# Half of the cached latent tiles gathered channel-outermost from a second copy of the cache, in a decoder step on eight cores

## The diff under test

Chunks 3, 4, 5 and 6 (tiles 24 to 55) get their latents a second time, from `cache_cols`, a copy of the cache laid out with the channel outermost: one row of 256 floats for each page and channel. For each such chunk GpSimd issues eight more indirect gathers, one a page, each of 128 rows of 1 KB, into one of two `columns` slots. ScalarE and VectorE make c_hi and c_lo from that slot in SBUF, with a strided view, in place of the transposed latents in PSUM; TensorE makes only the rotary transpose of every fourth such tile. The latents in rows are still gathered for the later weighted sum. The row numbers of the pages are made by one VectorE operation. The slots share SBUF with xT0, xT1 and x_hi, so the first two xT loads and the first x_hi wait for the last such tile.

```diff
+PAGES = CHUNK // PAGE
+SUBS = PAGE // PER
+BY_COLUMN = (3, 4, 5, 6)
+column_slot = lambda c: (BY_COLUMN.index(c) % 2, 16 * PAGES * (BY_COLUMN.index(c) // 2 + 1))
+by_column = lambda t: t // PER in BY_COLUMN
+turns = lambda t: sum(1 for u in range(t + 1) if not by_column(u) or u % BATCH == 0)
...
+    columns = Area(nc, x_at, o.at).place("columns", [P, 2, PAGES, 2, P])
...
+    columns_of = lambda t: columns[:, column_slot(t // PER)[0], :, :, t % PER * SUBS:(t % PER + 1) * SUBS].rearrange("p g c s -> p c g s")
+    turned_of = lambda t: bank(t % 2)[:, 0:2 * P].rearrange("p (c g s) -> p c g s", c=2, s=SUBS)
+    by_page = lambda x: x.rearrange("p c (g s) -> p c g s", s=SUBS)
+    latents_of = lambda t: columns_of(t) if by_column(t) else turned_of(t)
...
+        sp.wait_ge(s["lo_done"], (BY_COLUMN[-1] + 1) * PER)
         for i in range(2):
             sp.dma_start(xT[i][:], io["xT"][i]).then_inc(xT_in[i], 16)
...
+        def gather_columns(c):
+            n = BY_COLUMN.index(c)
+            if n >= 2:
+                pool.wait_ge(*columns_landed(BY_COLUMN[n - 2]))
+                pool.wait_ge(s["lo_done"], (BY_COLUMN[n - 2] + 1) * PER)
+            for g in range(PAGES):
+                at = bass.IndirectOffsetOnAxis(ap=page_row[:, c * PAGES + g:c * PAGES + g + 1], axis=0)
+                nc.gpsimd.indirect_dma_start(columns[:, column_slot(c)[0], g].rearrange("p c n -> p (c n)"), None, io["cache_cols"], at)\
+                    .then_inc(columns_landed(c)[0], 16)
...
         gather(3, 12)
+        pool.wait_ge(s["index_set"], 2)
+        pool.wait_ge(s["q_spun"], 2)
+        gather_columns(BY_COLUMN[0])
         pool.wait_ge(uq_in[-1], 48)
         nc.gpsimd.tensor_tensor(w_lat[:], w_lat[:], many("g_mix").unsqueeze(2).to_broadcast([P, DC, LAT]), ALU.mult)\
             .then_inc(s["w_lat_scaled"], 1)
         gather(4, 17)
+        gather_columns(BY_COLUMN[1])
...
         gather(5, 29)
+        gather_columns(BY_COLUMN[2])
         gather(6, 33)
...
         for c in range(CHUNKS + 1):
+            if c == 1:
+                gather_columns(BY_COLUMN[3])
             if c == 3:
                 gather(7, 43)
...
@@ turn(t) of TensorE
+            if by_column(t) and t % BATCH:
+                return
...
             elif t % BATCH == 0:
-                nc.tensor.transpose(out[:, 2 * P:3 * P], rotary_keys(t, BATCH), ident[:])
+                rotary = nc.tensor.transpose(out[:, 2 * P:3 * P], rotary_keys(t, BATCH), ident[:])
+            if by_column(t):
+                rotary.then_inc(s["turned"], 1)
+                return
             nc.tensor.transpose(out[:, 0:P], src[:, 0:P], ident[:])
             nc.tensor.transpose(out[:, P:2 * P], src[:, P:2 * P], ident[:]).then_inc(s["turned"], 1)
...
@@ c_high(t) of ScalarE
-            act.wait_ge(s["turned"], t + 1)
+            if by_column(t):
+                act.wait_ge(*columns_landed(t // PER))
+            if not by_column(t) or t % BATCH == 0:
+                act.wait_ge(s["turned"], turns(t))
...
-            run(c_hi[:, t % 3], bank(t % 2)[:, 0:2 * P].rearrange("p (c n) -> p c n", c=2), copy).then_inc(s["hi_done"], 1)
+            run(by_page(c_hi[:, t % 3]), latents_of(t), copy).then_inc(s["hi_done"], 1)
...
         def x_high(i):
+            if i == 0:
+                act.wait_ge(s["lo_done"], (BY_COLUMN[-1] + 1) * PER)
...
@@ c_low(t) of VectorE
-            tt(c_lo[:, t % 3], bank(t % 2)[:, 0:2 * P].rearrange("p (c n) -> p c n", c=2), c_hi[:, t % 3].bitcast(F32), ALU.subtract)\
-                .then_inc(s["lo_done"], 1)
+            tt(by_page(c_lo[:, t % 3]), latents_of(t), by_page(c_hi[:, t % 3].bitcast(F32)), ALU.subtract).then_inc(s["lo_done"], 1)
...
+            if t == LATE_AT[-1] + 4:
+                dve.wait_ge(page_of_in, 32)
+                ts(page_row[:], page_of[:], float(P), col("row"), ALU.mult, ALU.add).then_inc(s["index_set"], 1)
...
+        "page_of": np.repeat(a["page_table"][c][None], P, 0),
...
+        "cache_cols": a["cache_ckv"][0].reshape(-1, SUBS, PER, 2, P).transpose(0, 4, 3, 2, 1).reshape(-1, 2 * P),
```

More of the change, by code:

```diff
@@ L120 @@
                   ("conv_b", FC), ("state_conv", 2 * FC), ("state_pool", NG * HIST), ("g_qn", 1), ("g_kn", 1),
-                  ("keep_halo", 1), ("sub_row", 1), ("new_mask", 1)):
+                  ("keep_halo", 1), ("sub_row", 1), ("new_mask", 1), ("row", 1)):
     COLS[_name] = (_at, _at + _n)
@@ L301, in build @@
     wk_hi, wk_lo = o.place("wk_hi", [P, 2, 2, SCORED], F32R), o.place("wk_lo", [P, 2, 2, SCORED], F32R)
+    page_of, page_row = (o.place(n, [P, PAST // PAGE], I32) for n in ("page_of", "page_row"))
     o = Area(nc, late_at, nc.sbuf_top)
@@ L331, in build @@
     slot_in = [sem(f"slot_in{n}") for n in range(2)]
-    xT_in, x_nat_in = ([sem(f"{k}_in{n}") for n in range(X_BUFS)] for k in ("xT", "x_nat"))
+    columns_in = [sem(f"columns_in{n}") for n in range(2)]
+    xT_in = [sem(f"xT_in{n}") for n in range(X_BUFS)]
     w_o_in = uq_in[0:2]
     ring_in = [sem(f"ring_in{n}") for n in range(RING)]
+    x_nat_in = ring_in[0:X_BUFS]
+    ring_landed = lambda n: (ring_in[n % RING], 16 * (n // RING + 1) + (16 * PT // X_BUFS if n % RING < X_BUFS else 0))
+    page_of_in = own_in[1]
     block = stack.enter_context(nc.Block(no_gpsimd_drain=True))
@@ L359, in build @@
     gathered = lambda c: (slot_in[GATHERED[c][0]], GATHERED[c][1])
+    columns_landed = lambda c: (columns_in[column_slot(c)[0]], column_slot(c)[1])
+    columns_of = lambda t: columns[:, column_slot(t // PER)[0], :, :, t % PER * SUBS:(t % PER + 1) * SUBS].rearrange("p g c s -> p c g s")
+    turned_of = lambda t: bank(t % 2)[:, 0:2 * P].rearrange("p (c g s) -> p c g s", c=2, s=SUBS)
+    by_page = lambda x: x.rearrange("p c (g s) -> p c g s", s=SUBS)
+    latents_of = lambda t: columns_of(t) if by_column(t) else turned_of(t)
     mixed_for = lambda n: (n + 1) // 2
@@ L400, in _ @@
         sp.wait_ge(s["keyed"], 3)
+        sp.dma_start(page_of[:], io["page_of"]).then_inc(page_of_in, 16)
         sp.dma_start(w_lat[:], io["w_lat"]).then_inc(uq_in[-1], 16)
@@ L973, in gate_part @@
         def gate_part(f):
-            pe.wait_ge(ring_in[f % RING], 16 * (f // RING + 1))
+            pe.wait_ge(*ring_landed(f))
             w = ring[:, f % RING, :].rearrange("p (a k n) -> p a k n", a=2, k=DC)
@@ L1009, in _ @@
                 pe.wait_ge(s["y_ready"], d - 1)
-            pe.wait_ge(ring_in[n % RING], 16 * (n // RING + 1))
+            pe.wait_ge(*ring_landed(n))
             for j in range(FH):
@@ L1661, in core_inputs @@
         "keep_halo": np.full((P, 1), float(c > 0), np.float32), "sub_row": part % (PAGE // PER),
-        "new_mask": np.where(part == 0, 0.0, MASKED).astype(np.float32),
+        "new_mask": np.where(part == 0, 0.0, MASKED).astype(np.float32), "row": part,
     }
```

## What the kernel has to compute

```python
PAST_LEN, PAGE_SIZE, KV_LORA_RANK, N_HEADS = 8192, 128, 256, 8
QK_NOPE_DIM, QK_ROPE_DIM = 64, 32

def mla_keys(ckv, kpe, w_uk, g_kn):
    k_nope = jnp.einsum('btc,chd->bthd', ckv, w_uk)
    k_pe = jnp.broadcast_to(kpe[:, :, None, :], k_nope.shape[:3] + (QK_ROPE_DIM,)).astype(k_nope.dtype)
    return rms_norm(jnp.concatenate([k_nope, k_pe], axis=-1), qk_gain(g_kn))

def mla_attend_sample(q, ckv_new, kpe_new, cache_ckv, cache_kpe, page_table, w_uk, w_uv, g_kn):
    def update(carry, ckv_blk, kpe_blk, mask):
        m, l, acc = carry
        k = mla_keys(ckv_blk, kpe_blk, w_uk, g_kn).astype(jnp.float32)
        s = jnp.einsum('bqhd,bkhd->bhqk', qf, k) * scale
        ...
        acc = acc * alpha[..., None] + jnp.einsum('bhqk,bkc->bhqc', p, ckv_blk.astype(jnp.float32))
        return (m_new, l, acc)
    def page_step(carry, phys):
        return update(carry, cache_ckv[phys], cache_kpe[phys], None), None
    carry, _ = lax.scan(page_step, init, page_table.T)
    ...
```

## Baseline

| | |
|---|---|
| Times of three runs | 402.62, 403.18, 405.46 us; median 403.18 |
| Profiled execution, span of the slowest core (no separate time is recorded for it) | 401.7 us |
| Spans of the eight cores | 397.5 to 401.7 us |
| TensorE matmul, busy | 385.7 us (96%) |
| VectorE, busy | 239.2 us (60%) |
| ScalarE, busy | 163.6 us (41%) |
| GpSimd, busy | 103.2 us (26%) |
| TensorE in the stretch 100 to 180 us | 80 of 80 us busy, granted clock 1.00 |
| GpSimd in the stretch 60 to 120 us | 32.1 of 60 us busy |
| Software DMA queue | 1,328 packets, 9.65 MB |

### Profiler output for the unedited kernel

How to read it: one execution, slowest core, us unless ns; L and a number is a source line. 1 busy time by engine, 2 the same in 40 slices (tenths; PEclk the granted TensorE clock), 3 DMA queues, 4 the chain that set the end, 5 groups by cost and what they waited for, 6 DMA issues and landing times.

```text
span 401.7 us, 8345 instructions; the slowest of 8 cores (397.5 to 401.7 us)
## 1 busy us (share of the span) xinstructions
PE 385.7 (96%) x3246; PEld 361.1 (90%) x3246; DVE 239.2 (60%) x602; ACT 163.6 (41%) x448; POOL 103.2 (26%) x123
## 2 busy tenths in 40 slices
PE   4978999999999999999999999999999999999996
PEld 4978999999999999996897556699999999999996
DVE  2453485666687677869674346534888888880000
ACT  3113257658777774863458253522211111110000
POOL 2010085492821150686122123302101111010000
PEclk9996999999999999999999999999999999999999
DMA  7975455709698003410000039959899996768900
GB/s 204 284 235 185 157 148 178 217 7 317 110 186 275 1 2 103 161 55 16 6 0 2 0 108 308 343 202 317 280 286 279 305 300 217 216 191 270 282 22 19
DMA packets 16186, 68.20 MB, mean 170 GB/s; under 512 B 2049, under 2 KB 4977, under 8 KB 12177
## 3 DMA queue, kind: packets, MB, share of 16 engines
q1 hardware_dynamic: 14818, 58.01, 46.5%
q0 software_dynamic: 1328, 9.65, 8.3%
HBM read 66.87 MB, written 0.78 MB: 168 GB/s over the span
## 4 chain that ended last, share of the span: by engine, by line
PE 84%; issue 5%; DMA 4%; SPq 3%; POOL 2%; ACT 1%; DVE 1%; POOLq 0%
PE banks L699 24%; PE banks L981 10%; PE banks L1015 10%; PE banks L989 10%; DMA w_uk<-in_w_uk 4%; PE banks L902 4%; PE banks L847 3%; PE banks L771 2%; PE banks L772 2%; PE banks L690 2%; PE banks L861 2%; PE banks L775 2%; PE banks L802 2%; PE banks L691 2%; POOL probs L584 2%
## 5 line engine op out<-in xcount | busy, mean ns | idle before, releaser
L699 PE MATMUL banks<-wk_hi,c_hi 128*128 128x260 f32 x260 | 58.7, 308 | 0.0
L699 PE MATMUL banks<-wk_hi,c_lo 128*128 128x260 f32 x260 | 53.3, 287 | 0.0
L699 PE MATMUL banks<-wk_lo,c_hi 128*128 128x260 f32 x260 | 53.1, 286 | 0.0
L1362 DVE TENSOR_REDUCE d_ss<-sq_d 128x8 f32<-128x512 f32 x65 | 44.3, 682 | 4.5 <-ACT sq_d L1098 1.8
L981 PE MATMUL banks<-h2T,ring 128*128 128x131 f32 x352 | 43.4, 275 | 0.4 <-DVE x1T L1553 0.4
L1346 DVE TENSOR_TENSOR c_lo<-banks,c_hi 128x256 fp32r<-128x256 f32 x65 | 27.3, 421 | 27.2 <-ACT c_hi L1077 26.8
L989 PE MATMUL banks<-h2T,ring 128*128 128x129 f32 x352 | 42.9, 275 | 0.0
L981 PEld LDWEIGHTS banks<-h2T,ring 128*128 128x128 f32 x352 | 41.4, 190 | 0.6 <-DVE x1T L1553 0.6
L699 PEld LDWEIGHTS banks<-wk_hi,c_hi 128*128 128x128 f32 x260 | 40.6, 193 | 0.6 <-ACT d_raw L1099 0.2
L989 PEld LDWEIGHTS banks<-h2T,ring 128*128 128x128 f32 x352 | 41.0, 191 | 0.0
L699 PEld LDWEIGHTS banks<-wk_lo,c_hi 128*128 128x128 f32 x260 | 40.9, 193 | 0.0
(11 more groups left out here) (326 smaller groups left out, 766.0 us busy)
## 6 DMA issues: line engine op xcount, KB each, us to landing
ring<-in_w_gu SPq DMA_DIRECT2D x22, 1024.0 KB, 6.2
ring<-in_w_down SPq DMA_DIRECT2D x16, 704.0 KB, 5.2
x_nat<-in_x_nat SPq DMA_DIRECT2D x8, 512.0 KB, 6.7
xT<-in_xT SPq DMA_DIRECT2D x8, 512.0 KB, 4.0
w_o<-in_w_o SPq DMA_DIRECT2D x7, 512.0 KB, 7.9
w_own<-in_w_own SPq DMA_DIRECT2D x4, 512.0 KB, 8.4
w_uq<-in_w_uq SPq DMA_DIRECT2D x2, 576.0 KB, 12.6
w_lat<-in_w_lat SPq DMA_DIRECT2D x1, 1152.0 KB, 5.9
```

Source lines behind the costliest of these rows:

```text
L699: last = nc.tensor.matmul(keys_of(t)[:, a, 0:SCORED], x[:, t % 3, ck, :], w[:, ck, a, :], start=(n == 0), stop=(n == len(terms) - 1))
L1362: vec.tensor_reduce(d_ss[:, t, :], sq_d[:, t % 2, :].rearrange("p (h d) -> p h d", d=DN), AX.X, ALU.add).then_inc(s["summed"], 1)
```

## Measured

Run time went up by 7.9%.

The changed kernel takes 435.31 us (median of 5 runs, 433.58 to 438.86) beside 404.87 us for the kernel before (5 runs, 402.62 to 405.82). The ratio is 1.079, with an interval of 1.074 to 1.084: slower by about 30 us, above the range of the prediction.

A forecast was written before the change was run, and what follows sets the result against it. The prediction took TensorE to bound the scoring of cached tiles; its terms, -7 + 6 + 3 + 3 + 1, gave about +6 to +7 us, so 410 us, range 398 to 417.

The forecast's parts named there:

- TensorE bounds the stage, and 64 transposes fewer take 7 to 7.7 us off: While cached tiles are scored TensorE never rests; 64 latent transposes dropped, 0.12 us each, take 7 to 7.7 us off.
- A gather costs GpSimd 1 us whatever the bytes, 8 us a set: On GpSimd's queue, each of 32 added indirect gathers takes 1 us, so 8 us a chunk, whatever the bytes.
- The way to the other side, a gather of 0.4 us: Gathers of 1 KB rows hold GpSimd 0.4 us, queries slip 2.3 us: 397 us; faster by over 1% given 0.17.
- The queries come 7.1 us later and ScalarE stalls some 6 us: Two gather sets delay GpSimd's query arithmetic to 96.0 from 88.8; ScalarE stalls at w_lat_hi, TensorE 5 to 7 us.
- kpe_sq, summed by VectorE, costs TensorE 3 + 3 us: GpSimd's kpe_sq ready near 118, second piece about 126; each costs TensorE 2 to 4 us after the buffered tiles.
- squaring x_nat adds 1 us: On ScalarE, squaring of x_nat (1.3 us) falls in shorter tiles and adds about 1 us.
- The clock may cost more: TensorE's granted clock was 0.6 after its early idling, so new gaps may cost more; no size given.

## Looking back

### Why the prediction was wrong

The prediction was 410 us, 398 to 417; the kernel takes 435.3 beside 404.9. **The main cause of the outcome is the number of indirect gathers: eight in a row for each chunk. They hold GpSimd 9.7 us a set, which costs 15 to 16 us on a die where nothing else happens, and while they are under way TensorE's signals to the other engines are held back on one die, whose cores take 13 to 14 us more than those of the other.** Measured: with the 32 gathers issued and nothing else changed (all tiles still transposed on TensorE) the cores took 415.1 us on one die and 428.8 us on the other, where the kernel before took 399.9; with GpSimd kept busy about as long by arithmetic and no gather, 416.4 and 415.6; with the same bytes in one gather a chunk, 401.8 and 401.6. The sum is 15 + 14 + 1 = 30 us, the last being the distance from the gathers alone (415.1 and 428.8) to the whole change (416.2 and 430.0); 30.4 were measured.

On the undisturbed die the loss can be added up from one core. From tile 20 to tile 56 it took 80.9 us, where the kernel before took 64.7: TensorE stood 9.2 us behind the queries, 5.3 us for a stretched c_lo and 2.3 us for the sum of kpe_sq, up to 5 us went with the lower clock that followed, and the dropped transposes gave back 5.6: +16.2 us, both added up and measured. The forecast for all of this was 6 to 7.

Point by point:

- *TensorE bounds the stage, and 64 transposes fewer take 7 to 7.7 us off.* The first half held: every stall of another engine that outlived the two or three buffered tiles showed up as idle TensorE. The gain came out smaller: four tiles took 6.95 us and now take 6.25, so a transpose was worth 0.09 us of the stream and not 0.12, and all of them 5.6 us. And it is not seen in the time: with the gathers in both, the kernel without the 64 transposes was 1 us slower than the one with them on either die. **This step failed: the gain was booked whole, and reading the latents from SBUF was put at nothing, while it made VectorE's c_lo collide with GpSimd.** A c_lo that meets w_lat_lo (5.3 us on GpSimd) lasted 7.74 us in the changed kernel and 6.47 us with one gather a chunk, where TensorE stood 4.4 us for it; beside the same w_lat_lo, c_lo from PSUM took 0.42 us. The Trainium skill states this in "SBUF — State Buffer", section "SBUF: two separate sides": VectorE and GpSimd share a port pair that one instruction holds to its end, and a VectorE operation with two SBUF inputs takes it against a GpSimd operation that reads SBUF. By that rule, the traces agree in which operations are stretched: c_lo has two SBUF inputs only when it reads the columns, and only those are. The page gives the pair to the instruction that starts first, and on this they do not decide, as the stretched c_lo starts ahead of w_lat_lo in the timeline (113.04 and 114.62 us) and starts on GpSimd are rough.
- *A gather costs GpSimd 1 us whatever the bytes, 8 us a set.* Right in kind, small by a fifth. It is 0.95 us and 0.27 us between two, so 9.7 us a set. It does not go by bytes (0.95 us with 64-byte rows) and hardly by rows (0.865 us with 32 instead of 128). The way to the other side, a gather of 0.4 us, did not come about.
- *The queries come 7.1 us later and ScalarE stalls some 6 us.* The mechanism was right and the term too small: counted from the gather of chunk 3 the queries came 10.5 us later, ScalarE stood 9.69 us (by the forecast's own figures, 96.0 less 90.57, it would have been 5.4), and leaving out the one set in front of them gave back 10 us on either die.
- *kpe_sq, summed by VectorE, costs TensorE 3 + 3 us.* Near in size: on the undisturbed die VectorE waited 4.6 us for its second piece and TensorE 2.3 us behind it; at the first the long c_lo held both instead. With the gathers alone, and no long c_lo, VectorE waited 8.1 us for the two and TensorE 4.7. That squaring x_nat adds 1 us was not tested.
- *The clock may cost more.* It did: on core 5 the granted clock was 0.84, 0.83 and 0.83 in the 10 us from 100, 120 and 130 us, each after TensorE had stood. In the kernel before it was 1.00 in all three. A granted clock of 0.84 for 10 us is a loss of 1.6 us of full-speed work (2.4 GHz; the lower level is 1.2), so the three lose up to 5 us (1.6 + 1.7 + 1.7). This is part of the 16 us.
- **The step that was missing, and the largest error, is the held-back signals.** The prediction priced the gathers by the time that they take of GpSimd's queue and took their traffic for free. On one die ScalarE waited up to 7.79 us for transposes that TensorE had issued long before; the increments came together, 1.0 us after the gathers' last packet had ended. Such waits add up to 16 to 22 us on each core of that die, and to 6 to 29 us in the variants that kept eight gathers in a row. Runs with 64-byte rows (431.7 us) and with 32 rows a gather (435.4 us) kept them, and they were absent with one gather a chunk and with arithmetic in place of the gathers.

What stays open: why one die and not the other, and by what path gathers on GpSimd's queue hold back what TensorE signals. The die was the first in the runs of the changed kernel and the second on both chips of the experiments. Two or four gathers in a row, or gathers spaced out, were not tried, so how many it takes is not known; single gathers, which the kernel before issues eight times, show no such wait. Two leads are on record and untested. The disturbed cores record only 75 to 112 of the 512 landing increments of the column gathers, the others nearly all, so the load may be the increments and not the gathers as such. And all spans come from executions that were being recorded, so whether the signals are late without the recording is not shown.

### What to carry to other kernels

Price an indirect gather by its number on GpSimd, here 1.2 us each almost regardless of rows and bytes, and lay data out so that one gather brings what eight would; then put those 1.2 us into GpSimd's queue in front of everything that waits behind them. Before moving an operand of a VectorE operation from PSUM to SBUF, look at what GpSimd runs beside it, and count the operation as longer than the longest of those (6.47 and 7.74 us beside one of 5.3). A dropped instruction is best priced by the pace of whole tiles, not by one distance between two starts: 0.09 us here, where the starts said 0.12. And read the spans of all eight cores: two groups of cores are two causes, and a consumer that waits on work its producer had long issued points to the signals, not to the work.

### What the runs showed of the hardware that was not expected

- While eight indirect gathers on GpSimd's queue followed each other, 1.22 us apart, the waits for TensorE's semaphore increments grew up to 8.1 us long on all cores of one die, and on the core looked at the increments came in one burst (four within 0.21 us, up to 8 us after the work); of the other die one core had a single such wait, of 3.0 us, in one run. The waits were there with 64 KB and with 1 MB a chunk. On the disturbed cores most landing increments of these gathers are missing from the trace (75 to 112 of 512 are there; 504 to 508 on the other die).
- An indirect gather of 32 rows of 4 KB held GpSimd 0.865 us, one of 128 rows of 64 bytes 0.949 us, one of 128 rows of 8 KB 0.97 us (mean of four).
- One VectorE operation of 0.42 us was held up to 7.74 us by a GpSimd operation of 5.3 us that, by the timeline, began 1.6 us after it. Starts on GpSimd are rough, and two DMA issues of GpSimd (at 113.24 and 113.95 us) lie before w_lat_lo, so what held it in its first us is not shown. Beside the column gathers c_lo kept its 0.41 to 0.42 us.
